# Own-row products of a hybrid decoder layer on unsplit fp32 weights, with 64 stationary columns

**Trace summary.** The page is one execution under the profiler, slowest core; times in us unless marked ns, Lnnn a source line. Parts: engine busy times, 40 slices in busy tenths (PEclk is TensorE's granted clock), DMA queues, the critical chain, the costliest instruction groups (busy, mean ns, idle before and its releaser), DMA issues.

```text
span 656.4 us, 9180 instructions; the slowest of 8 cores (646.5 to 656.4 us)
## 1 busy us (share of the span) xinstructions
PE 560.1 (85%) x2576; PEld 454.0 (69%) x2576; DVE 519.0 (79%) x519; ACT 435.0 (66%) x520; POOL 199.8 (30%) x136
## 2 busy tenths in 40 slices
PE   2699698887999897999999978999999777787856
PEld 1367576775887686878888856788889565565645
DVE  4987777999589775866876875777778899998894
ACT  5766677786777846676767567656667657565760
POOL 2573243542244210220321120000003546645560
PEclk9899799898799798999999987799999989979897
DMA  7777455755565559647766869999879779999100
GB/s 202 214 222 218 148 165 170 198 162 172 166 199 164 181 193 324 218 170 260 240 201 212 279 203 317 333 344 339 292 237 349 248 280 317 317 320 338 68 9 16
DMA packets 42096, 147.78 MB, mean 225 GB/s; under 512 B 4800, under 2 KB 6464, under 8 KB 42048
## 3 DMA queue, kind: packets, MB, share of 16 engines
q1 hardware_dynamic: 40896, 145.76, 69.1%
q10 hardware_dynamic: 1152, 1.44, 0.7%
HBM read 146.66 MB, written 0.52 MB: 224 GB/s over the span
## 4 chain that ended last, share of the span: by engine, by line
PE 42%; DVE 19%; issue 18%; ACT 13%; DMA 6%; POOL 1%; DVEq 1%; ACTq 1%; SPq 0%; POOLq 0%
DVE w_hl L432 8%; PE bank L619 7%; PE bank L620 7%; ACT w_hl L796 6%; PE bank L605 4%; PE bank L606 4%; PE bank L607 4%; PE bank L704 4%; DMA stage<-w_slabs 3%; PE bank L647 2%; PE bank L634 2%; PE bank L636 2%; PE bank L635 2%; DVE xc L1029 2%; DMA stage<-xT 2%
## 5 line engine op out<-in xcount | busy, mean ns | idle before, releaser
L432 DVE TENSOR_TENSOR w_hl<-stage,w_hl 128x1024 fp32r<-128x1024 f32 x130 | 187.0, 1460 | 45.8 <-ACT w_hl L796 43.0
L796 ACT CAST w_hl<-stage 128x1024 fp32r<-128x1024 f32 x135 | 136.2, 1044 | 33.7 <-DMA stage<-w_slabs 18.8
L605 PE MATMUL bank<-act,w_hl 128*128 128x512 f32 x256 | 104.6, 408 | 19.8 <-DVE w_hl L432 13.1
L619 PE MATMUL bank<-w_hl,x_own 128*128 128x512 f32 x224 | 95.8, 428 | 10.7 <-ACT keep L837 9.4
L606 PE MATMUL bank<-act,w_hl 128*128 128x512 f32 x256 | 102.8, 402 | 0.0
L607 PE MATMUL bank<-act,w_hl 128*128 128x512 f32 x256 | 102.4, 400 | 0.0
L620 PE MATMUL bank<-w_hl,x_own 128*128 128x512 f32 x224 | 92.8, 414 | 0.0
L605 PEld LDWEIGHTS bank<-act,w_hl 128*128 128x128 f32 x256 | 49.8, 195 | 34.0 <-issue 23.4
L432 DVE TENSOR_TENSOR w_hl<-lru_stages,w_hl 128x1024 fp32r<-128x1024 f32 x41 | 60.0, 1489 | 10.3 <-ACT w_hl L796 9.5
L619 PEld LDWEIGHTS bank<-w_hl,x_own 128*128 128x128 f32 x224 | 45.3, 202 | 22.3 <-issue 13.5
L607 PEld LDWEIGHTS bank<-act,w_hl 128*128 128x128 f32 x256 | 49.9, 195 | 10.9
(11 more groups left out here) (211 smaller groups left out, 1151.6 us busy)
## 6 DMA issues: line engine op xcount, KB each, us to landing
stage<-w_slabs SPq DMA_DIRECT2D x135, 512.0 KB, 5.0
lru_stages<-w_slabs SPq DMA_DIRECT2D x43, 512.0 KB, 5.5
x_stages<-w_slabs SPq DMA_DIRECT2D x36, 512.0 KB, 8.0
probs_stages<-w_slabs SPq DMA_DIRECT2D x12, 512.0 KB, 6.9
qk_stages<-w_slabs SPq DMA_DIRECT2D x11, 512.0 KB, 6.1
early_stages<-w_slabs SPq DMA_DIRECT2D x9, 512.0 KB, 12.7
own_stages<-w_slabs SPq DMA_DIRECT2D x9, 512.0 KB, 5.8
stage<-xT SPq DMA_DIRECT2D x8, 512.0 KB, 5.9
```

The lines of the kernel that those rows point to most:

```text
L432: engine.tensor_tensor(w_lo[:, w % SPLITS, :], slot(LOAD_OF["w", w]), w_hi[:, w % SPLITS, :].bitcast(F32), ALU.subtract).then_inc(w_split_ ...
L605: pe.matmul(dst, hi, act[:, k, 0, :], start=k == 0, stop=False)
L619: pe.matmul(dst, own, w_hi[:, split, part], start=k == 0, stop=False)
L796: sc.copy(w_hi[:, w % SPLITS, :], slot(i)).then_inc(w_hi_ready, 1)
```

**Timings so far.**

- measured time, median of 3: 657.96 us (655.87 to 662.57)
- profiled execution, span of its slowest core (its own time): 656.4 us
- spans of its 8 cores: 646.5 to 656.4 us
- TensorE matmul busy: 560.1 us (85%), 2576 instructions
- VectorE busy: 519.0 us (79%), 519 instructions
- ScalarE busy: 435.0 us (66%), 520 instructions
- GpSimd busy: 199.8 us (30%), 136 instructions
- DMA: 147.78 MB, mean 225 GB/s
- mean granted TensorE clock, core 5: 0.932

**Task.**

```python
def rms_norm(x, g):
    xf = x.astype(jnp.float32)
    y = xf * lax.rsqrt(jnp.mean(xf * xf, axis=-1, keepdims=True) + EPS)
    return (y * g.astype(jnp.float32)).astype(x.dtype)
...
        h = rms_norm(x, norm_g[l])
        proj = jnp.einsum('bsd,de->bse', h, w_in[l])
        q, k, v, g_attn, xr, g_lru, m_attn, m_lru = jnp.split(proj, split_points, axis=-1)
        q = rms_norm(q.reshape(B, S, ATTN_HEADS, HEAD_DIM), q_norm_g[l])
        k = rms_norm(k.reshape(B, S, ATTN_HEADS, HEAD_DIM), k_norm_g[l])
        v = v.reshape(B, S, ATTN_HEADS, HEAD_DIM)
        ya = moba_attention(q, k, v).reshape(B, S, ATTN_WIDTH) * jax.nn.silu(g_attn)
        xr = causal_depthwise_conv(xr, conv_w[l], conv_b[l])
        yb = rg_lru(xr, lru_wr[l], lru_br[l], lru_wi[l], lru_bi[l], lru_lambda[l]) * jax.nn.silu(g_lru)
        ua = jnp.einsum('bse,ed->bsd', ya, w_up_attn[l])
        ub = jnp.einsum('bse,ed->bsd', yb, w_up_lru[l])
        merged = jax.nn.sigmoid(m_attn) * ua + jax.nn.sigmoid(m_lru) * ub
        x = x + jnp.einsum('bsd,de->bse', merged, w_out[l])
        pg = jax.nn.sigmoid(jnp.einsum('bsd,de->bse', rms_norm(x, ple_norm_g[l]), w_ple_gate[l]) + b_ple_gate[l])
        x = x + jnp.einsum('bsk,kd->bsd', p[l], w_ple[l]) * pg
```

**Modification.** Group slabs are no longer split. TensorE reads them as plain fp32 from where the DMA put them, with one product per chunk in place of two; the stationary operand is the 64 own rows in plain fp32 (`x_own`, `y_own`, `p_raw`, `merged`, `x1_gain`), and every chunk's product goes to rows 0 to 63 of its PSUM bank. The splits of those operands go too. `keep` and the fold handle 64 rows, with an identity matrix in place of the matrix that added the halves. The DMA into a buffer of a group slab now waits until TensorE has used it, not until it was split; the six split buffers serve the unit, rows and v slabs alone, and GpSimd splits no slabs. The diff, cut to its core:

```diff
-TAIL_AT = GROUP_END[GROUP_OF["ua", 0]] - HEADS // PAIR + 1
-POOL_SLABS = [w for w in range(TAIL_AT - 2, NW - 2) if w % 3 == 0]
-SPLIT_NO = {}
-for w in range(NW):
-    SPLIT_NO[w] = POOL_SLABS.index(w) if w in POOL_SLABS else w - sum(p < w for p in POOL_SLABS)
+SPLIT_SLABS = [w for w in range(NW) if SLABS[w][0] != "group"]
+SPLIT_NO = {w: i for i, w in enumerate(SPLIT_SLABS)}
...
-        merged = sb("merged", [P, KC, P], F32R)
-        x1_hl = sb("x1_hl", [P, KC, P], F32R)
+        merged = sb("merged", [P, KC, P])
+        x1_gain = sb("x1_gain", [P, KC, P])
...
-        with nc.sbuf_tensor("x_own", [P, KC, P], F32R) as x_own:
+        with nc.sbuf_tensor("x_own", [P, KC, P], F32) as x_own:
...
-        y_hl = sb("y_hl", [P, 2 * HEADS, P], F32R)
+        y_own = sb("y_own", [P, 2 * HEADS, OWN])
         p_raw = sb("p_raw", [P, PC, OWN])
-        p_hl = sb("p_hl", [P, PC, P], F32R)
...
         def wait_split(engine, w):
 
-            engine.wait_ge(w_split_pool if w in POOL_SLABS else w_split, SPLIT_NO[w] + 1)
+            engine.wait_ge(w_split, SPLIT_NO[w] + 1)
+
+        def wait_freed(engine, w):
+
+            if w in SPLIT_NO:
+                wait_split(engine, w)
+            else:
+                engine.wait_ge(slab_used, w + 1)
 
         def split_lo(engine, w):
-            engine.wait_ge(w_hi_ready, w + 1)
-            engine.tensor_tensor(w_lo[:, w % SPLITS, :], slot(LOAD_OF["w", w]), w_hi[:, w % SPLITS, :].bitcast(F32),
-                                 ALU.subtract).then_inc(w_split_pool if w in POOL_SLABS else w_split, 1)
+            at = SPLIT_NO[w]
+            engine.wait_ge(w_hi_ready, at + 1)
+            engine.tensor_tensor(w_lo[:, at % SPLITS, :], slot(LOAD_OF["w", w]), w_hi[:, at % SPLITS, :].bitcast(F32),
+                                 ALU.subtract).then_inc(w_split, 1)
...
                     if before == "w":
-                        wait_split(sy, m)
+                        wait_freed(sy, m)
...
-                if w + LEAD in POOL_SLABS:
-                    split_lo(pool, w + LEAD)
...
-            def group_slab(dst, split, kind, s, last):
+            def group_slab(dst, slab, kind, s, last):
+
                 for c in range(PAIR):
                     k = s * PAIR + c
                     if kind in OFF:
-                        own = x_own[:, k, :]
+                        own = x_own[:, k, 0:OWN]
                     else:
-                        own = {"ua": y_hl, "ub": y_hl, "ple": p_hl, "out": merged,
-                               "gate": x1_hl}[kind][:, k + (HEADS if kind == "ub" else 0), :]
-                    part = slice(c * SEQ, (c + 1) * SEQ)
-                    pe.matmul(dst, own, w_hi[:, split, part], start=k == 0, stop=False)
-                    mm = pe.matmul(dst, own, w_lo[:, split, part], start=False, stop=last and c == PAIR - 1)
+                        own = {"ua": y_own, "ub": y_own, "ple": p_raw, "out": merged,
+                               "gate": x1_gain}[kind][:, k + (HEADS if kind == "ub" else 0), 0:OWN]
+                    mm = pe.matmul(dst[0:OWN, :], own, slab[:, c * SEQ:(c + 1) * SEQ],
+                                   start=k == 0, stop=last and c == PAIR - 1)
...
                     what, n, s = SLABS[w]
-                    wait_split(pe, w)
+                    if what == "group":
+                        i = LOAD_OF["w", w]
+                        pe.wait_ge(loaded[SLOT[i]], LOADED[i])
+                    else:
+                        wait_split(pe, w)
+                        split = SPLIT_NO[w] % SPLITS
...
                                 pe.wait_ge(px_split, KC)
                             if kind == "ub":
-                                pe.wait_ge(y_split, Y_NO["yb", 1] + 1)
+                                pe.wait_ge(yb_ready, 2)
                             if kind == "ple":
-                                pe.wait_ge(p_split, 1)
+                                pe.wait_ge(p_loaded, 16)
                         if kind == "ua" and s % PAIR == 0:
-                            pe.wait_ge(y_split, Y_NO["ya", s // PAIR] + 1)
+                            pe.wait_ge(ya_ready, s // PAIR + 1)
                         if kind == "out" and c == 0 and s % PAIR == 0:
-                            pe.wait_ge(merged_split, s // PAIR + 1)
+                            pe.wait_ge(merge_ready, s // PAIR + 1)
                         if kind == "gate" and c == 0 and s % PAIR == 0:
-                            pe.wait_ge(x1_split, s // PAIR + 1)
-                        group_slab(bank[BANK_OF[n]][:, :], w % SPLITS, kind, s, s == CHUNKS[kind] // PAIR - 1)
+                            pe.wait_ge(x1_gained, s // PAIR + 1)
+                        group_slab(bank[BANK_OF[n]], slot(LOAD_OF["w", w]), kind, s, s == CHUNKS[kind] // PAIR - 1)
...
                         for c in range(GC):
-                            mm = pe.matmul(fold_of(n)[:, c, :], keep[:, n % 2, c * P:(c + 1) * P], fold_m[:, :],
-                                           start=True, stop=True)
+                            mm = pe.matmul(fold_of(n)[:, c, :], keep[0:OWN, n % 2, c * P:(c + 1) * P],
+                                           ident[0:OWN, 0:OWN], start=True, stop=True)
...
             def split_hi(w):
                 i = LOAD_OF["w", w]
+                at = SPLIT_NO[w]
                 sc.wait_ge(loaded[SLOT[i]], LOADED[i])
-                if w >= SPLITS:
-                    sc.wait_ge(slab_used, w - SPLITS + 1)
-                sc.copy(w_hi[:, w % SPLITS, :], slot(i)).then_inc(w_hi_ready, 1)
+                if at >= SPLITS:
+                    sc.wait_ge(slab_used, SPLIT_SLABS[at - SPLITS] + 1)
+                sc.copy(w_hi[:, at % SPLITS, :], slot(i)).then_inc(w_hi_ready, 1)
...
-                if w < NW:
+                if w in SPLIT_NO:
...
-                        sc.copy(keep[:, n % 2, :], bank[BANK_OF[n]][:, :]).then_inc(kept, 1)
+                        sc.copy(keep[0:OWN, n % 2, :], bank[BANK_OF[n]][0:OWN, :]).then_inc(kept, 1)
...
-                    if name in ("ya_split", "yb_split"):
-                        sc.wait_ge(ya_ready if name == "ya_split" else yb_ready, n + 1)
-                        c = n + (HEADS // GC if name == "yb_split" else 0)
-                        sc.copy(hi_of(y_hl, c), y_tmp[:, :, :]).then_inc(y_hi_ready, 1)
...
-            dve.tensor_copy(x_own[:, :, OWN:P], act[:, :, 1, OWN0:SEQ].bitcast(F32)).then_inc(x_own_lo, 1)
+            dve.wait_ge(x_hi_ready, KC)
+            dve.tensor_tensor(x_own[:, :, 0:OWN], act[:, :, 0, OWN0:SEQ].bitcast(F32),
+                              act[:, :, 1, OWN0:SEQ].bitcast(F32), ALU.add).then_inc(x_own_ready, 1)
             for w in range(2, len(STEPS) + STEP_LEAD):
-                if w < NW and w not in POOL_SLABS:
+                if w in SPLIT_NO:
...
-                        dve.tensor_copy(keep[:, n % 2, :], bank[BANK_OF[n]][:, :]).then_inc(kept, 1)
-                    if name == "p_split":
-                        dve.wait_ge(p_hi, 1)
-                        dve.tensor_tensor(p_hl[:, :, OWN:P], p_raw[:, :, :], p_hl[:, :, 0:OWN].bitcast(F32), ALU.subtract)\
-                            .then_inc(p_split, 1)
+                        dve.tensor_copy(keep[0:OWN, n % 2, :], bank[BANK_OF[n]][0:OWN, :]).then_inc(kept, 1)
...
-                                dve.wait_ge(merged_split, c)
+                            if c == 0:
+                                for i in range(2):
+                                    wait_freed(dve, LOADS[LAST_LOAD["merged", i]][1])
+                            else:
+                                dve.wait_ge(merge_ready, c)
                             dve.tensor_tensor(tmp[:, :, :], four(ma, c), fold_of(n), ALU.mult).then_inc(fold_taken, 1)
                             dve.wait_ge(fold_taken, n + 1)
-                            dve.tensor_tensor(tmp[:, :, :], tmp[:, :, :], four(ml, c), ALU.add).then_inc(merge_ready, 1)
+                            dve.tensor_tensor(own_of(merged, c), tmp[:, :, :], four(ml, c), ALU.add).then_inc(merge_ready, 1)
...
-                    if name == "finish" and GROUPS[n][0] == "ua":
-                        c = GROUPS[n][1]
-                        dve.wait_ge(merged_hi, c + 1)
-                        dve.tensor_tensor(lo_of(merged, c), tmp[:, :, :], hi_of(merged, c).bitcast(F32), ALU.subtract)\
-                            .then_inc(merged_split, 1)
-                    if name == "finish" and GROUPS[n][0] == "out":
-                        c = GROUPS[n][1]
-                        dve.wait_ge(x1_hi, c + 1)
-                        dve.tensor_tensor(lo_of(x1_hl, c), tmp[:, :, :], hi_of(x1_hl, c).bitcast(F32), ALU.subtract)\
-                            .then_inc(x1_split, 1)
```

More of the change, by code:

```diff
@@ L384, in layer @@
         loaded = {s: sem(f"loaded_{s[0]}{s[1]}") for s in SLOTS}
-        w_hi_ready, w_split, w_split_pool, slab_used = (
-            sem(n) for n in ("w_hi_ready", "w_split", "w_split_pool", "slab_used"))
```

(72 more changed lines are left out.)

**After the run.** The kernel now needs 15.1% more time.

The change made the kernel slower. The runs of the changed kernel had a median of 768.95 us, and the ratio to the kernel before is 1.1515, with a 95% interval of 1.1433 to 1.1596. The median holds two runs of 778.43 and 812.05 us in which cores lost clock, while the ratio goes by the other two, 757.66 and 759.48 us, which stand beside the profile's span of 756.1 us. The forecast was 775 us, 742 to 806.

A forecast was written before the change was run, and what follows sets the result against it. The prediction took TensorE to bound the kernel wherever own-row groups fill the schedule. It summed 656 + 170 (chunks) - 45 (pauses) - 10 (clock) = 771, raised to 775 us for lower clock, range 742 to 806.

The forecast's parts named there:

- The price per chunk: Group products on TensorE: one unsplit fp32 product costs 0.86 us against 0.46, 0.40 us more; over 424 chunks 170 us more.
- 64 stationary columns save nothing: Group products: 64 columns of weights instead of 128 leave the fp32 product at 0.86 us, as the 512 moving columns stay.
- The rival of the prediction: Group products with 64 columns of weights keep 0.46 us a chunk, freed splits give about 45 us: 612 us; chance faster 0.04.
- the fold's time: Fold turns on TensorE: they keep their count and, as expected, their time; no us added to the sum.
- All in the same 64 columns, so nothing runs side by side: Group products on TensorE: all chunks go to the same 64 columns, so none overlap and each costs 0.40 us more.
- The freed splits give little: VectorE, ScalarE and GpSimd slab splits go, but almost none of that work lies under a bound in the middle.
- The term for the pauses: TensorE's pauses in recurrent stage (23 us) and tail (some 32 us): most hidden, 45 us back with the rest.
- The head's pause: Start of the kernel: TensorE's pause of 20 us there stays.
- The clock term: TensorE: a busier engine may regain some clock, 10 us back.
- took 4 again: End of the sum: part of the added work may meet the lower clock, so 771 became 775 us.

**Why the prediction was right.**

**The main cause.** An unsplit fp32 product of 512 moving columns runs as two TensorE instructions of 0.43 us each, where the two products on split halves took 0.23 us each. A chunk costs 0.86 us and not 0.46, over 424 chunks, on the engine that bounds the kernel. Runs on the chip show it from both sides. With this product put into the kernel before, all splits kept and a slab's buffer held until TensorE has used it, the kernel took 783.04 us against 661.14 (ratio 1.1855), more than the full change's 1.1515. With the changed kernel put back to two fp32r products a chunk (on a stand-in operand, with no splits and the same loads and waits), it took 613.38 us (ratio 0.9289).

The four kernels side by side, each by its slowest core (us; the two last columns are TensorE's waits for a result of GpSimd in the recurrent stage, `parts`, and for VectorE's copy out of PSUM, `keep`):

| products of a chunk | splits of group slabs | span | TensorE busy | without a matmul | mean clock | wait, `parts` | wait, `keep` |
|---|---|---|---|---|---|---|---|
| rounded (before) | kept | 656.4 | 560.1 | 96.3 | 0.932 | 11.8 | 12.4 |
| fp32, 128 columns | kept | 777.0 | 703.5 | 73.5 | 0.963 | 18.4 | 1.2 |
| rounded, on a stand-in | none | 608.7 | 545.3 | 63.4 | 0.955 | 9.1 | 1.2 |
| fp32, 64 columns (changed) | none | 756.1 | 722.3 | 33.8 | 0.981 | 0.2 | 1.2 |

**The price per chunk was read from a row of the kernel before, and held.** The prediction took 0.86 us from the one unsplit fp32 product that was already there, the sum of squares against ones, which starts at 35.55 us and is followed by the next at 36.41 at full clock. After the change, 16 fp32 instructions in the tail took 6.87 us, 0.86 us a chunk. The Trainium skill, "FP8 and Floating Point Precision", section "TensorE Precision Notes", says that true fp32 takes four passes through the array. The traces fit this: two instructions of 0.43 us are four times 0.21 us, close to the 0.23 us of one fp32r product.

**That 64 stationary columns save nothing held.** The rival of the prediction was that the narrower operand runs at the split products' pace and the kernel ends at 612 us. The fp32 instruction takes 0.429 us with 64 and with 128 stationary columns alike, and the fp32r product 0.23 us with either. At 512 moving columns the pace is set by their type, not by the number of stationary columns.

**The narrow operand even costs something, a term that the sum did not have.** The forecast left the fold's time as it was. The turns themselves did keep theirs (272, busy 38.8 us before and 37.4 after), but going from the 64-column fp32 products to other work and back got dearer. First the kernel with fp32 products on 128 columns, then the changed kernel, both at full clock (start, duration):

```profile
663.68 3.60 PE L623 MATMUL bank<-lru_stages,merged 128*128 128x512 f32 x8
667.12 1.00 PE L708 MATMUL bank<-fold_m,keep 128*128 128x64 f32 x8
667.96 1.94 PE L623 MATMUL bank<-lru_stages,merged 128*128 128x512 f32 x4
...
639.80 3.60 PE L613 MATMUL bank<-lru_stages,merged 128*64 128x512 f32 x8
643.33 1.10 PE L702 MATMUL bank<-ident,keep 64*128 64x64 f32 x8
644.36 1.93 PE L613 MATMUL bank<-lru_stages,merged 128*64 128x512 f32 x4
```

Eight fp32 instructions and a fold take 667.96 - 663.68 = 4.28 us with 128 columns and 644.36 - 639.80 = 4.56 us with 64. TensorE leaves the group products 91 times; at 0.28 us each that is 25 us, an estimate from this one place. It fits the sums: with the same 848 fp32 instructions at the same 0.429 us TensorE is busy for 722.3 us in the changed kernel and for 703.5 us with 128 columns, although the changed kernel has the higher clock. Where the group has fp32r products on 64 columns, the next product of a unit follows its last one after the usual 0.23 us (39.74 to 39.97 us), so the number of columns alone is not the reason. Which part of the change of form costs the time stays open.

**"All in the same 64 columns, so nothing runs side by side" held, and it is half of the price.** With odd chunks sent to PSUM rows 64 to 127, so that neighbours use different columns of the array, 12 fp32 instructions took 2.63 us, 0.219 us each, and the kernel 624.47 us (ratio 0.9452). The Trainium skill, "TensorEngine Tiling (Array Packing)", section "Theoretical Speedup", gives up to twofold for a dimension of 64 or less; measured here it is 0.429 / 0.219 = 1.96. So the loss of the change needs both: fp32's two long instructions per chunk, and all chunks on one half of the array.

**The freed splits give little, as forecast, since TensorE is the bound.** VectorE lost 282 us of work and ScalarE 207. From the kernel that has the fp32 product and keeps all splits to the changed kernel the ratio goes from 1.1855 to 1.1515, 3% (that step also makes operand, copies and fold smaller): TensorE's pauses fall by 73.5 - 33.8 = 39.7 us, and its busy time rises by 18.8 us. At the pace of rounded products the missing splits and the rest of the new structure are worth 7%: 661.14 to 613.38 us, and there the loads already bound the last part.

**The term for the pauses was too small.** The prediction gave back 45 us of TensorE's pauses. TensorE's time without a matmul was 656.4 - 560.1 = 96.3 us before and is 756.1 - 722.3 = 33.8 us after: 62.5 us came back. The stages that it looked at (head, recurrent stage, tail) hold 20 + 23 + 32 = 75 us of the 96.3. It put the pauses down to splits and copies, but half of the 23 us in the recurrent stage, 11.8 us, was the wait for GpSimd's `parts`. TensorE's waits before (total us, times, longest):

```profile
PE bank L619 <- DVE w_hl L432: 14.3, 11, 2.5
...
PE bank L704 <- DVE keep L1001: 12.4, 8, 3.5
PE bank L716 <- POOL parts L564: 11.8, 4, 5.1
PE bank L619 <- ACT keep L837: 9.4, 2, 5.3
```

and after, for the last three of these causes:

```profile
PE bank L613 <- ACT keep L831: 3.1, 2, 2.2
PE bank L702 <- DVE keep L984: 1.2, 1, 1.2
PE bank L714 <- POOL parts L558: 0.2, 1, 0.2
```

The wait for splits of group slabs is gone because there are none. The others differ in what removed them, as the table shows. The wait for VectorE's copy (683 ns with 64 rows, 684 ns with 128) falls from 12.4 to 1.2 us with either half of the change, longer products or no splits. The wait for `parts` needs both: with longer products alone it rises to 18.4 us, with missing splits alone it is 9.1, and only together 0.2. In all, longer products alone take away 22.8 us of pauses, missing splits (with the rest of the structure) 32.9, both 62.5. The head's pause stayed, as forecast: 40 - 21.8 = 18.2 us of its 40 us, of it 11.4 us for the second unit's first split.

**The clock term was too small as well, and the switches hid it.** The mean granted clock rose from 0.932 to 0.981. The time lost to the lower clock is (1 - 0.932) x 656.4 = 44.6 us before and (1 - 0.981) x 756.1 = 14.4 us after: some 30 us less, a small part of it in pauses, where the forecast gave 10 back and took 4 again. The added busy time is 722.3 - 560.1 = 162.2 us. As an estimate, 170 for the chunks, 25 for the switches and 30 back from the clock make 165. So it is in part luck that the forecast's 170 - 10 + 4 = 164 us meets the 162.2: two terms that it had at 6 and at nothing nearly cancel. No run here holds the clock apart from the rest.

In sum 162.2 - 62.5 = 99.7 us, from a span of 656.4 to 756.1. The forecast of 775 was 19 us above, nearly all of it the pauses.

**What to carry to other kernels.**

A split in two rounded halves whose products share one stationary operand of 64 + 64 columns already uses both halves of the columns; one unsplit fp32 product in 64 columns costs nearly twice that on TensorE, so it can pay only where TensorE has time to spare. If the splits are to go, send neighbouring chunks to different halves of the columns and add the halves in a step that exists anyway: this took the same fp32 work from a ratio of 1.15 to 0.95. Look beside the price of the new instruction at what it costs to change between it and its neighbours. And price a new instruction from the nearest of its kind in the trace, by the distance from start to start and with the clock of that stretch beside it, as the distance alone can mislead: in the kernel before, rounded products start at 399.77, 400.19 and 400.62 us, 0.43 us apart, at a granted clock of 0.50, the distance of one fp32 instruction at full clock.

**What the runs showed of the hardware.**

Two fp32 instructions of 512 moving columns run side by side in the two halves of the columns even though each chunk's own pair shares a half: 0.219 us each in steady state, which is even a little under the 0.23 us of an fp32r product. With TensorE relieved in this way, DMA held 326 GB/s over 80 us at a share of 0.98, and in the last 64 us two loads of slabs make up 38.5 us of the chain that ended last. Going from fp32 products on 64 stationary columns to a fold and back took 0.28 us more than with 128 columns (4.56 against 4.28 us, eight products and the fold). A copy from PSUM to SBUF of half the partitions saved nothing (683 against 684 ns on VectorE, 578 against 587 ns on ScalarE).
